# The opening of an encoder layer: both halves of each weight part ahead of the next modulation part, and the first scaling of h on two engines

## The diff under test

- The order of the loads: behind the first part of w_ada come rows 0 to 511 of both halves of w_in's first columns, behind the second part rows 512 to 767 of both, behind the third rows 768 to 1023 of both. Before, the half s=0 came behind everything else. The x tiles move with them: tiles 1, 2 and 3 one place earlier, tiles 4 and 5 ahead of the third part of w_ada.
- TensorE: the half s=0 of the first three units is interleaved with s=1; the half s=0 of the fourth unit is done in one go behind transposes(2).
- The first scaling of h (features 0 to 511, 512 positions) was on ScalarE, eight instructions. Positions 0 to 255 stay there, 256 to 511 are done on VectorE, with a semaphore of their own.
- The orders of ScalarE's casts and of VectorE's sums, scalings and x tiles follow.

```diff
--- before.py
+++ after.py
@@ -108,14 +108,13 @@
     wcast_at = {n: [("w", 1, 1 - (n - 4) // 2, 4 * (n % 2) + jj) for jj in (0, 2)] for n in range(4, 8)}
 
     pieces = [("mod", 0, j) for j in range(KD)]
-    pieces += [("w", 0, 1, 0), ("w", 0, 1, 2)]
-    pieces += [("mod", 1, jj) for jj in range(0, KD, 2)] + [("w", 0, 1, 4)]
-    pieces += [("mod", 2, jj) for jj in range(0, KD, 2)] + [("w", 0, 1, 6)]
-    pieces += [("w", 0, 0, jj) for jj in range(0, KD, 2)]
+    pieces += [("w", 0, s, jj) for s in (1, 0) for jj in (0, 2)]
+    pieces += [("mod", 1, jj) for jj in range(0, KD, 2)] + [("w", 0, s, 4) for s in (1, 0)]
+    pieces += [("mod", 2, jj) for jj in range(0, KD, 2)] + [("w", 0, s, 6) for s in (1, 0)]
     pieces += [("w", 1, s, jj) for s in (1, 0) for jj in range(0, KD, 2)]
     piece_at = {piece: p for p, piece in enumerate(pieces)}
-    x_behind = {1: (0,), 3: (1,), 4: (2,), 5: (3,)}
-    x_behind[piece_at[("w", 0, 0, 2)]] = (4, 5)
+    x_behind = {1: (0,), 2: (1,), 3: (2,), 4: (3,)}
+    x_behind[piece_at[("w", 0, 0, 4)]] = (4, 5)
     x_behind[piece_at[("w", 0, 0, 6)]] = (6, 7)
     summed, first_cast = 0, 0
     taken_by = {}
@@ -322,9 +321,9 @@
             sem(n) for n in ("const", "ident", "cact", "ada_acc", "mod_out", "gs", "taps_half", "wsT_made",
                              "bm_made", "gate_acc", "gmat", "fold", "zeros"))
 
-        s_xsq, s_xms, s_xrs, s_xs, s_hTd, s_raw, s_aff, s_low, s_wcast, s_hTa, s_th, s_G = (
+        s_xsq, s_xms, s_xrs, s_xs, s_hTd, s_raw, s_aff, s_low, s_lowd, s_wcast, s_hTa, s_th, s_G = (
             sem(n) for n in ("x_sq", "x_ms", "x_rstd", "x_scaled", "hT_dve", "hT_unscaled", "hT_first_scaled",
-                             "hT_first_low", "w_cast_act", "hT_act", "th", "glu"))
+                             "hT_first_low", "hT_first_low_dve", "w_cast_act", "hT_act", "th", "glu"))
 
         s_bn, s_vmv, s_vms, s_vrs, s_vnm, s_vhat, s_sgb, s_ub, s_tt, s_sp, s_cev, s_gp = (
             sem(n) for n in ("v_bn", "v_mv", "v_var", "v_rstd", "v_nm", "v_hat", "sgb", "ub", "sp_tt", "sp_done",
@@ -346,7 +345,7 @@
             if kind == "xt" and m == 1:
                 return (s_raw, key[1] + 1) if key[1] < 2 else (s_hTa, 4 * (key[1] - 1))
             if kind == "xt":
-                return (s_low, 4 * (key[1] + 1)) if key[1] < 2 else (s_hTd, 4 * (key[1] - 1))
+                return ((s_low, s_lowd)[key[1]], 4) if key[1] < 2 else (s_hTd, 4 * (key[1] - 1))
             if kind == "z":
                 return (s_G, s_th)[m], key[1] + 1
             if kind == "cv":
@@ -385,7 +384,7 @@
         def hT_ready(t, j):
 
             if j < 4 and t < 4:
-                return s_low, 4 * (t // 2) + j + 1
+                return (s_low, s_lowd)[t // 2], j + 1
             if j < 4:
                 return s_hTd, 4 * (t // 2 - 2) + j + 1
             if t < 4:
@@ -728,7 +727,7 @@
 
             def first_units(s, jj):
                 pe.wait_ge(*taken(("w", 0, s, jj)))
-                for n in range(FIRST):
+                for n in range(FIRST if s else FIRST - 1):
                     z_piece(n, s, jj)
 
             def glu_half(n, s):
@@ -831,16 +830,19 @@
             pe.wait_ge(s_const, 1)
             transposes(1)
             modulation(0)
-            for jj in (0, 2):
-                first_units(1, jj)
+            first_units(1, 0)
+            first_units(1, 2)
+            first_units(0, 0)
             modulation(1)
+            first_units(0, 2)
             first_units(1, 4)
             modulation(2)
+            first_units(0, 4)
             first_units(1, 6)
-            for jj in (0, 2, 4):
-                first_units(0, jj)
+            first_units(0, 6)
             transposes(2)
-            first_units(0, 6)
+            for jj in range(0, KD, 2):
+                z_piece(FIRST - 1, 0, jj)
 
             for n in range(FIRST, NU):
                 glu_half(n, 1)
@@ -933,10 +935,10 @@
                               in_=psb(b)[:, 0:1024].rearrange("p (j c) -> p j c", j=4),
                               func=AF.Copy).then_inc(s_raw, 1)
 
-            def hT_low(hb):
-                b = bank(("xt", hb), 0)
+            def hT_low():
+                ac.wait_ge(*filled(("xt", 0), 0))
                 for j in range(4):
-                    ac.activation(out=hT[:, 0, j, hb * 256:hb * 256 + 256], in_=psb(b)[:, j * 256:j * 256 + 256],
+                    ac.activation(out=hT[:, 0, j, 0:256], in_=psb(bank(("xt", 0), 0))[:, j * 256:j * 256 + 256],
                                   func=AF.Identity, bias=shiftv[:, j:j + 1], scale=Gs[:, j:j + 1]).then_inc(s_low, 1)
 
             def w_cast(piece):
@@ -1009,17 +1011,14 @@
             w_cast(("w", 0, 1, 0))
             w_cast(("w", 0, 1, 2))
             ac.wait_ge(s_gs, 1)
-            ac.wait_ge(*filled(("xt", 0), 0))
-            ac.wait_ge(*filled(("xt", 1), 0))
-            for hb in range(2):
-                hT_low(hb)
-            w_cast(("w", 0, 1, 4))
-            w_cast(("w", 0, 1, 6))
+            hT_low()
             w_cast(("w", 0, 0, 0))
             w_cast(("w", 0, 0, 2))
+            w_cast(("w", 0, 1, 4))
+            w_cast(("w", 0, 0, 4))
             x_sq(4)
             x_sq(5)
-            w_cast(("w", 0, 0, 4))
+            w_cast(("w", 0, 1, 6))
             w_cast(("w", 0, 0, 6))
             ac.wait_ge(s_gs, 3)
 
@@ -1117,6 +1116,13 @@
                                         op1=ALU.mult).then_inc(s_gs, 1)
                 ve.wait_ge(s_gs, e + 1)
 
+            def hT_low():
+                ve.wait_ge(*filled(("xt", 1), 0))
+                for j in range(4):
+                    ve.tensor_scalar(out=hT[:, 0, j, 256:512], in0=psb(bank(("xt", 1), 0))[:, j * 256:j * 256 + 256],
+                                     scalar1=Gs[:, j:j + 1], scalar2=shiftv[:, j:j + 1], op0=ALU.mult,
+                                     op1=ALU.add).then_inc(s_lowd, 1)
+
             def first_scaled(e):
                 ve.wait_ge(s_raw, 2)
                 for j in mod_js[e]:
@@ -1234,35 +1240,35 @@
                 dst = sga[i % 2][:, :, 256 * h:256 * h + 256]
                 ve.tensor_tensor(out=dst, in0=sact[:, hb % 2, :, :], in1=dst, op=ALU.mult).then_inc(s_ya, 1)
 
-            for j in range(3):
-                ada_acc(0, j)
+            ada_acc(0, 0)
+            ada_acc(0, 1)
             x_ms(0)
-            ada_acc(0, 3)
+            ada_acc(0, 2)
             x_scale(0)
             x_ms(1)
+            ada_acc(0, 3)
+            x_scale(1)
+            x_ms(2)
             ada_acc(0, 4)
-            x_scale(1)
-            ada_acc(0, 5)
-            x_ms(2)
-            ada_acc(0, 6)
             x_scale(2)
             x_ms(3)
+            ada_acc(0, 5)
+            x_scale(3)
+            ada_acc(0, 6)
             ada_acc(0, 7)
-            x_scale(3)
             ve.wait_ge(ld_vecs, 16)
-            ada_acc(1, 0)
             mod_out(0)
-            for jj in (2, 4, 6):
+            hT_low()
+            for jj in (0, 2, 4, 6):
                 ada_acc(1, jj)
-            ada_acc(2, 0)
             mod_out(1)
             first_scaled(1)
-            for jj in (2, 4, 6):
+            x_ready(4)
+            for jj in (0, 2, 4, 6):
                 ada_acc(2, jj)
+            x_ready(5)
             mod_out(2)
             first_scaled(2)
-            x_ready(4)
-            x_ready(5)
             hT_evac(2)
 
             for n in range(NU):
```

## The computation

```python
mod = jnp.einsum("bd,de->be", silu(c), w_ada) + b_ada
shift, scale, gate = jnp.split(mod, 3, axis=-1)
h = rms_norm(x, norm_g) * (1.0 + scale[:, None, :]) + shift[:, None, :]
z = jnp.einsum("bsd,de->bse", h, w_in)                # 1024 -> 6144 columns
a, a_glu, a_gate, u, v, b_gate = jnp.split(z, SPLITS, axis=-1)
y_a = conv_group(a * sigmoid(a_glu), ...) * silu(a_gate)   # depthwise conv 31, LayerNorm, swish
y_b = u * (W_s LN(v) + b) * silu(b_gate)                   # chunks of 128 positions
y = concat([y_a, y_b]) @ w_out
x = x + gate[:, None, :] * y
return rms_norm(x, final_g)
```

## The kernel as it stood

| | before |
|---|---|
| median of 3 runs | 1022.55 us (1022.44 to 1023.29) |
| span of the profiled execution, slowest core (core 5) | 1021.4 us |
| spans of the eight cores | 1014.2 to 1021.4 us |
| TensorE busy | 975.8 us (96%) |
| VectorE busy | 547.8 us (54%) |
| ScalarE busy | 417.6 us (41%) |
| chain that ended last | PE 90%, DMA 5% |

### Its profile

One profiled execution on the slowest core, in us unless ns is written; L12 is line 12 of the kernel. 1 busy time (PEld: TensorE's weight loads), 2 busy tenths in 40 slices (PEclk: granted clock), 3 DMA queues, 4 the chain that ended last, 5 costly groups with the idle time before them and its releaser, 6 DMA issues.

```text
span 1021.4 us, 18049 instructions; the slowest of 8 cores (1014.2 to 1021.4 us)
## 1 busy us (share of the span) xinstructions
PE 975.8 (96%) x5928; PEld 480.4 (47%) x5928; DVE 547.8 (54%) x1050; ACT 417.6 (41%) x719; POOL 110.7 (11%) x188
## 2 busy tenths in 40 slices
PE   0699999999999999999999999999999999999997
PEld 0444444444445555445555554454444444444443
DVE  4644345444336766656676756655453735537243
ACT  2452443443335636444535442145244242442511
POOL 2000101111100000000001000011211202112011
PEclk9889999999999999999999999999999999999998
DMA  8995598788778798988879784445546444564342
GB/s 270 334 315 169 190 252 189 217 240 204 177 208 230 211 249 214 259 265 194 252 181 261 222 214 80 161 140 196 185 143 222 148 165 166 177 202 151 110 145 102
DMA packets 128466, 204.52 MB, mean 200 GB/s; under 512 B 82246, under 2 KB 90438, under 8 KB 121208
## 3 DMA queue, kind: packets, MB, share of 16 engines
q1 hardware_dynamic: 121608, 178.72, 59.0%
q0 software_dynamic: 6768, 24.64, 9.4%
HBM read 160.99 MB, written 50.74 MB: 207 GB/s over the span
## 4 chain that ended last, share of the span: by engine, by line
PE 90%; DMA 5%; DVE 1%; issue 1%; SPq 1%; ACT 1%; POOL 0%; DVEq 0%; POOLq 0%; ACTq 0%
PE ps L778 31%; PE ps L825 22%; PE ps L743 20%; PE ps L875 9%; DMA sb_T<-taps_scratch 3%; PE ps L770 2%; PE ps L724 2%; DMA sb_ada<-w_mod 2%; PE ps L787 1%; PE ps L805 1%; PE ps L711 1%; PE ps L758 1%; DVE sb_accq L1102 0%; SPq L467 0%; ACT sb_hT L925 0%
## 5 line engine op out<-in xcount | busy, mean ns | idle before, releaser
L778 PE MATMUL ps<-sb_hT,sb_wb 128*128 128x512 bf16 x1024 | 233.0, 381 | 0.0
L743 PE MATMUL ps<-sb_wa,sb_hT 128*128 128x512 bf16 x960 | 210.0, 379 | 0.9 <-ACT sb_hT L925 0.9
L778 PEld LDWEIGHTS ps<-sb_hT,sb_wb 128*128 128x128 bf16 x1024 | 97.7, 98 | 107.5 <-issue 2.1
L743 PEld LDWEIGHTS ps<-sb_wa,sb_hT 128*128 128x128 bf16 x960 | 93.3, 98 | 112.2 <-issue 3.0
L825 PE MATMUL ps<-sb_wout,sb_sga 128*128 128x512 bf16 x512 | 120.9, 379 | 0.0
L825 PE MATMUL ps<-sb_wout,sb_ybt 128*128 128x512 bf16 x512 | 120.9, 379 | 0.0
L875 PE MATMUL ps<-sb_wb,sb_hT 128*128 128x512 bf16 x512 | 114.7, 379 | 0.0
L778 PE MATMUL ps<-sb_hT,sb_wg 128*128 128x512 bf16 x512 | 111.8, 379 | 0.0
L1177 DVE SCALAR_TENSOR_TENSOR sb_Gt<-sb_th,ps 128x512 bf16<-128x512 bf16 x64 | 43.7, 686 | 111.4 <-PE ps L743 110.3
L1061 ACT ACTIVATE sb_sgb<-ps 128x512 bf16<-128x512 f32 x64 | 38.2, 597 | 140.4 <-PE ps L778 140.4
L963 ACT ACTIVATE sb_Gp<-sb_Gw 128x336 bf16<-128x336 bf16 x128 | 94.1, 774 | 1.5 <-DMA sb_Gw<-glu_scratch 1.5
(11 more groups left out here) (83 smaller groups left out, 899.9 us busy)
## 6 DMA issues: line engine op xcount, KB each, us to landing
sb_T<-taps_scratch SPq DMA_DIRECT2D x32, 1024.0 KB, 10.2
sb_xt<-x SPq DMA_DIRECT2D x32, 512.0 KB, 9.4
sb_hT<-hT_scratch SPq DMA_DIRECT2D x16, 1024.0 KB, 10.1
sb_xres<-x SPq DMA_DIRECT2D x32, 512.0 KB, 3.7
out<-sb_xres POOLq DMA_DIRECT2D x31, 512.0 KB, 3.2
sb_Gw<-glu_scratch SPq DMA_DIRECT2D x8, 1344.0 KB, 13.5
conv_scratch<-sb_Gw SPq DMA_DIRECT2D x8, 1029.0 KB
sb_ada<-w_first SPq DMA_DIRECT2D x16, 512.0 KB, 18.4
```

What stands on the lines that cost most here:

```text
L743: mm = pe.matmul(ps[:, b, :], lhsT=hT[:, (t // 4) % 2, j, (t % 4) * 128:(t % 4) * 128 + 128], rhs=wa[:, s, j, 512 * u:512 * u + 512], star ...
L778: mm = pe.matmul(ps[:, b, :], lhsT=w[:, j, c * 128:(c + 1) * 128], rhs=hT[:, n % 2, j, :], start=(j == 0), stop=(j == KD - 1))
```

## On the chip

New time over old: 1.0016, so close to no change.

The changed kernel takes 1.0016 of the time of the kernel before (95% interval 1.0010 to 1.0023): 1.6 us more. The median is 1024.28 us against 1022.67 us, each of 20 runs. Three of the 20 runs of the changed kernel (1102 to 1157 us) had all four cores of one die at a lower granted clock, 0.86 to 0.93 instead of 0.99, and are left out of the ratio. In a second comparison the two kernels stood at 1.0020 (1.0003 to 1.0036).

The account below looks back on a forecast made before the run. From about 64 us TensorE runs almost without a gap, so the fifth unit's start counts. Modulation(2) 5.3 us later, against 16.2 us of TensorE work behind it cut to 12.3, gave +1.4 us: 1023.8 us, range 1021.2 to 1026.4.

Parts of the forecast that it names:

- Loads back to back: Loads of the opening: half-megabyte transfers follow each other without a gap, about 1.8 us each, about 330 GB/s overall.
- The landing: Last piece of w_ada's third part: becomes the 28th transfer, lands at 51.2 to 51.8 us; modulation(2) at 53.2, 5.3 later.
- the pace of the loads: Opening's transfers: about 1.8 us each, from the 24th landing at 44.64 us and the 27th at 50.03.
- What the moved work gives back: TensorE behind modulation(2): 28 first-unit matmuls left instead of 40, 16.2 us down to 12.3.
- The clock: TensorE after its idle wait: low level again for 5.9 us, 14 matmuls of 0.43 us, then six at 0.21.
- 65.5 against 64.13: Start of the fifth unit in us, changed kernel against kernel before: 1.4 us later.
- The split scaling and the earlier x tiles: Start of the opening's matmuls: first ones one to two microseconds earlier, ending in the wait for the third modulation.
- The slower one: First units: granted clock low until they are done, 3 us more, 1027 us; slower by over 0.2% had chance 0.30.
- the faster one: Wait before modulation(2): clock stays high, some 3 us less, about 1021 us; faster by over 0.2% had chance 0.16.

## Afterwards

### Why the prediction of a small loss was right, and which of its terms were off

**The main cause.** The kernel got slower by 1.6 us (1.0016, interval 1.0010 to 1.0023) because three weight pieces and two x tiles, five half-megabyte transfers, now go ahead of the last piece of the third part of w_ada. The third modulation needs that part, and the last scaling of h hangs on it. Modulation(2), TensorE's product with the sums of that part, moved from 47.55 to 52.40 us on the mean of the eight cores (the mean core, below). The new order of loads alone, put into the kernel before, moved it to 52.55 and cost 5.7 us (1.0056). The matmuls that the change moves ahead of modulation(2) shorten what is left behind it from 14.8 to 11.3 us, 3.5 us. The net is a fifth unit (the first work of TensorE behind the opening) 1.3 us later, and from there TensorE is busy almost without a gap, so a late start isn't made up. The forecast was 1023.8 us for the changed kernel, 1.25 us above the 1022.55 us known before; it took 1024.28 us, and the kernel before 1022.67 us in the same comparison.

**Loads back to back: right.** The DMA engines were busy for 0.97 to 1.01 of the time between 45.8 and 60.7 us after the change, at 299 to 322 GB/s. The place in the queue was the time. The Trainium skill's HBM Reference, section "Specifications (TRN2)", gives about 358 GB/s for each core when both cores of a pair stream; the rates here lie below that.

**The landing: the delay nearly right, the instant late.** The prediction had the last piece of the third part land at 51.2 to 51.8 us, added two sums behind it, and so put modulation(2) at 53.2 us, 5.3 us later than before. It came at 51.7 to 52.8, 4.85 us later on the mean core. The term that was too large is the pace of the loads, 1.8 us for each transfer, read from three of them. In the changed kernel the seven transfers from the 22nd to the 29th took 11.24 us on the mean core (40.70 to 51.94), 1.6 us each. Where VectorE waited for the last piece, on cores 0 and 2, it landed at 50.56 and 51.00 us, and modulation(2) followed 1.76 us later, so the two sums behind the landing were right. On the other six VectorE had no wait left by then: on core 4 the second of the four pieces landed at 46.5 us, and the six sums from there, 0.84 us apart, ended at 51.5. Sums and landings run at nearly one pace (two sums for each piece, 1.7 us).

Five transfers of 1.6 us are 8 us, and the delay was 4.85. The rest is slack that the kernel before had: there the part had landed before VectorE came to it, since VectorE summed without a wait until 47.75 us on core 5, while the transfer behind the part had landed at 44.64. The prediction had seen this. With x tiles 4 and 5 put behind, two transfers fewer, modulation(2) started at 50.21 us, 2.2 us earlier, although in that run the loads ahead of the difference came 0.9 us later.

**What the moved work gives back: right in size.** Forecast: 16.2 us behind modulation(2) down to 12.3, 3.9 us less. Measured on the mean core: 14.8 down to 11.3, 3.5 us less. Both numbers of the forecast were too high, by 1.4 and 1.0 us, because they were read on core 5: the first is its own stretch, the second takes over its 5.9 us at the low clock. That was one of two cores that did modulation(2) at the low clock before the change (1.84 us); the six others did it in 1.02 us. The fifth unit of before was at 64.13 on core 5 and at 62.38 on the mean core. So "65.5 against 64.13" named two instants that were each too late, and their difference, 1.4 us, met the measured 1.34 because both errors went the same way. That closeness is luck. The delay was forecast 0.5 us too large and the gain 0.4 us too large as well. This was the weak step: the opening's length differs by 3.3 us between the cores, and it was read from one.

**The clock: the level right, its length too long on most cores.** The forecast had the low level again for some 14 products behind the wait. After the change all eight cores ran modulation(2) in 1.84 us, with a granted clock of 0.50 behind an idle stretch of about 8 us. On core 4 the 20 products behind it took 7.28 us; 14 at 0.43 and 6 at 0.21 make 7.3. Core 4 was the slowest in this: the 20 products took 5.8 to 7.3 us, 6.5 on the mean core, which at those two prices is about 10 slow ones. Filling that wait with matmuls that nobody reads brought the stretch from 11.3 down to 8.9 us. Filling the waits of the kernel before gave 1.8 us there, since most of its cores had kept the high clock for part of the time. The difference, about 0.6 us of the 1.3, would be the clock's share of the loss. It isn't shown, because with both kernels filled the changed one was about as far behind as without: its fifth unit came 2.1 us later, about 0.8 us of it from loads that came later in that one profile, and its ratio was 0.0015 higher (0.9994 against 0.9979). The delay of the third part outweighs the moved work at an equal clock too.

**The split scaling and the earlier x tiles: right that they end in a wait.** The forecast had the first products one to two microseconds earlier. They came 2.1 us earlier (31.8 against 33.9 us), and TensorE then stood idle for 6.8 to 8.7 us ahead of modulation(2). Alone, this part moved the fifth unit 0.7 us forward, and the kernel's time by no more than could be measured (0.9993, 0.9983 to 1.0003).

**The two ways to the other side.** The slower one, a clock low until the first units were through, and the faster one, a clock held over the wait, did not come about. The second was made by hand with the filled wait: the fifth unit came 1.3 us earlier than in the changed kernel and the ratio was 0.9994 (0.9973 to 1.0014), which doesn't separate it from the kernel before.

**What stays open.** From the fifth unit to the end the cores of one execution differ by 6 us, before and after alike, and which core is the slowest changes from run to run. Where that spread comes from was not looked into. The ratios of single kernels have intervals of up to 0.2% to either side, and two profiles of the changed kernel put the fifth unit 0.5 us apart (63.72 and 64.25), so whether the clock has a share in the net loss is open. The fifth unit's shifts all refer to one profiled execution of the kernel before.

### What to carry to other kernels

Where loads run back to back, cost a new order by counting the transfers ahead of the one that everything else waits for, and take off the time for which that one had lain unused: five of half a megabyte at 1.6 us each were 4.9 us here, and moving 12 matmuls out of the way gave back 3.5. An earlier start ahead of a wait is lost in the wait if the wait's own end doesn't move forward too: the first products came 2.1 us earlier, TensorE idled about 8 us where it had idled about 2, and it left that wait at half its clock. Read an instant of a shared opening on all cores before it enters a sum, since one core was 1.8 us off the mean.

### What was not expected of the hardware

Matmuls with no use, in waits of 1.3 to 3.3 us, made the kernel before faster by 2.1 us (0.9979, 0.9968 to 0.9991), although they add 26 products of 0.21 us. The short waits had let the granted clock drop at different instants on different cores: in the window from 54 to 57 us it was 1.00 on four of the eight cores and 0.50 to 0.88 on the others. With the waits filled all eight cores did modulation(2) in 1.02 us, and their fifth units started within 0.74 us of each other (59.91 to 60.65), where they had been 3.3 us apart.
